# First layer of a fused eight-stage network: x also loaded transposed, key-value columns of the input projection first, small loads merged, products of zeros ahead on TensorE

### Which function is being tuned?

```python
h = rms_norm(x, attn_norm)            # x: 256 x 1024
proj = h @ w_in                       # 1024 x 704: 384 for q, 256 for kv, 64 for the rotary key
cq, ckv, k_pe = split(proj, [384, 640])
q  = rms_norm(cq,  q_a_norm)  @ w_uq  # 384 -> 8 heads
kv = rms_norm(ckv, kv_a_norm) @ w_ukv # 256 -> 8 heads
# relative bias of a later stage: rel_bias_table[bucket(pos_q - pos_k)]
```

### What was edited?

x comes in twice: once row-major as before (now only for the norm and the residual), once transposed by the host's layout (`c_xT`, four transfers of two 128-row blocks). The 16 transposes on TensorE go. Chunk 0 comes as two transfers and is split in two halves; TensorE uses its first 128 rows as soon as these are split. Columns 352 to 703 of the projection (the key-value part) are computed before columns 0 to 351, chunks 2 and 3 are interleaved by halves, and scaling, squares and norms are done separately for key-value and query. The 20 small transfers become three, laid out by the host, and one for the constants. Chunk 1 is issued before the small transfers and chunk 2 right behind them. TensorE starts with 26 products of zeros with 256 columns into a bank that is overwritten later. The orders of the MLA stage on TensorE, ScalarE and VectorE are rearranged to suit.

```diff
-        PAIRS = {C0[s_] - 1 for s_ in ("mlp0", "moba", "mlp1", "gdn")} | {C0["fox"] + 1}
+        PAIRS = {3, C0["fox"] + 1} | {C0[s_] - 1 for s_ in ("mlp0", "moba", "mlp1", "gdn")}
...
+            def warm(n):
+                L.wait_ge(s_z0, 1)
+                for _ in range(n):
+                    mm(P[4][:, 0:T], spread[:, 0:128], spread[:, :], True)
...
# TensorE
-            turn_x("mla", 0)
-            turn_x("mla", 1)
-            turn_x("mla", 2)
-            turn_x("mla", 3)
-            to(4, 0)
-            bias_mm(0)
+            warm(26)
+            to(3, 2)
             turn_c(0)
             turn_c(1)
+            to(4, 2)
             turn_c(2)
             turn_c(3)
             turn_c(4)
-            to(6, 2)
-            kpe_T()
+            to(5, 0)
+            bias_mm(0)
+            to(7, 2)
+            bias_mm(1)
+            bias_mm(2)
             to(7, 3)
...
# ScalarE
+            def hi_first():
+                L.wait_ge(s_r0, 16)
+                act(whi[0][:, 0:704], raw[0][:, 0:704], ACT.Copy).then_inc(s_h0, 1)
+            def xhi_first(j2):
+                L.wait_ge(s_c0, 16)
+                L.wait_ge(*XT_IN[j2])
+                for j in (2 * j2, 2 * j2 + 1):
+                    ins = act(xh[:, j, :], xT[:, j, :], ACT.Copy, scale=C("attn0", j))
+                ins.then_inc(s_xhi, 1)
...
-            hi(0)
-            xhi("mla", 0)
-            xhi("mla", 1)
-            xhi("mla", 2)
-            xhi("mla", 3)
+            hi_first()
+            hi_second()
+            xhi_first(0)
+            xhi_first(1)
             hi(1)
             hi(2)
+            rope_sin()
+            table("natural_log_exp_and_others")
+            xhi_first(2)
+            xhi_first(3)
             squares("mla")
             hi(3)
+            rsq("mla_x")
             hi(4)
-            rope_sin()
-            table("natural_log_exp_and_others")
-            rsq("mla_x")
-            proj_scale()
-            hi(5)
+            proj_scale(1)
+            ckv_squares()
...
# VectorE
-            lo(0)
-            xlo("mla", 0)
-            xlo("mla", 1)
-            xlo("mla", 2)
+            lo_first()
+            lo_second()
+            xlo_first(0)
+            read_positions()
+            rope_angle()
+            xlo_first(1)
             lo(1)
-            read_positions()
+            lo(2)
             bias_table()
-            xlo("mla", 3)
-            lo(2)
-            rope_angle()
+            xlo_first(2)
+            xlo_first(3)
+            rope_cos()
+            picks()
             mean_x("mla")
-            gain("mla")
             lo(3)
...
# transfers
             first_in()
-            load(0)
+            xT_in(0)
+            load_first()
+            load(1)
+            xT_in(1)
+            small_in()
+            load(2)
+            xT_in(2)
+            xT_in(3)
             x_in(0)
             x_in(1)
-            load(1)
-            small_in()
-            tables_in()
-            load(2)
             load(3)
+            constants_in()
             load(4)
```

More of the change, by code:

```diff
@@ L214, in rsq_tiles @@
             return [tile_(n) for _ in range(own)]
-        s_c0, s_xin, s_in, s_pr, s_pn, s_out = sem("s_c0"), [sem("s_xin0"), sem("s_xin1")], sem("s_in"), sem("s_pr"), sem("s_pn"), sem("s_out")
+        s_c0, s_xin, s_in, s_pr, s_pn, s_out = (sem(n) for n in ("s_c0", "s_xin", "s_in", "s_pr", "s_pn", "s_out"))
+        s_xT, s_r0, s_h0, s_l0 = [sem(f"s_xT{i}") for i in range(3)], sem("s_r0"), sem("s_h0"), sem("s_l0")
+        XT_IN = [(s_xT[0], 16), (s_xT[1], 16), (s_xT[2], 32), (s_xT[2], 32)]
         s_raw = [sem(f"s_raw{i}") for i in range(RING)]
-        o_pe, o_act, o_dve, o_pool = sem("o_pe"), sem("o_act"), sem("o_dve"), sem("o_pool")
-        s_hi, s_lod, s_lop, s_w = sem("s_hi"), sem("s_lod"), sem("s_lop"), sem("s_w")
+        o_pe, o_act, o_dve = sem("o_pe"), sem("o_act"), sem("o_dve")
+        s_hi, s_lod, s_w = sem("s_hi"), sem("s_lod"), sem("s_w")
         s_xt, s_xhi, s_xlo, s_res, s_ssq = sem("s_xt"), sem("s_xhi"), sem("s_xlo"), sem("s_res"), sem("s_ssq")
@@ L280, in done_before @@
             return full(C0[stage] - 1)
[L282 to L285, removed]
+        LO = [(s_lod, c + 1) for c in range(NC)]
         def wv(buf, c):
@@ L514, in quarter @@
                 wh, wl = wk(whi, c), wk(wlo, c)
-                if q == (1 if kind == "uq" else 0):
+                if c == 0 and q == 0:
+                    L.wait_ge(s_l0, 1)
+                elif q == (1 if kind == "uq" else 0):
                     if kind == "pw" and stage[:3] == "mlp":
@@ L520, in quarter @@
                 tok = None
-                if kind == "in":
-                    t, ch = q // 2, q % 2
+                if kind == "in" and c == 0:
+                    k, t = q // 2, q % 2
+                    if k == 1:
+                        L.wait_ge(*LO[0])
+                    s = slice(128 * t, 128 * t + 128)
+                    x_ready(stage, 0)
+                    for ch in range(2):
+                        b = t + 2 * (1 - ch)
+                        if k == 0:
+                            take(b, s_prj_a if t == 0 else s_prj_d, 2 - ch)
+                        a = 352 * ch
+                        tok = mm3(P[b][:, 0:352], xh[:, k, s], xl[:, k, s], wh[:, k, a:a + 352], wl[:, k, a:a + 352],
+                                  k == 0)
+                elif kind == "in":
+                    t, ch = q % 2, 1 - q // 2
                     a, n = 352 * ch, 352
                     s = slice(128 * t, 128 * t + 128)
-                    b = 2 * t + ch
-                    if c == 0:
-                        take(b, s_prj_a if t == 0 else s_prj_d, ch + 1)
+                    b = t + 2 * (1 - ch)
                     x_ready(stage, d["k0"] // 2)
@@ L530, in quarter @@
                         tok = mm3(P[b][:, 0:n], xh[:, d["k0"] + k, s], xl[:, d["k0"] + k, s], wh[:, k, a:a + n],
-                                  wl[:, k, a:a + n], c == 0 and k == 0)
+                                  wl[:, k, a:a + n], False)
                 elif kind == "kv":
@@ L656, in to @@
                     at[0] += 1
+            def warm(n):
+                L.wait_ge(s_z0, 1)
+                for _ in range(n):
+                    mm(P[4][:, 0:T], spread[:, 0:128], spread[:, :], True)
             def turn_x(stage, j2):
                 k = XROUND[stage]
[L661 to L665, removed]
+                L.wait_ge(s_res, 2 * (k - 1) + j2 // 2 + 1)
                 if stage[:3] == "mlp":
@@ L1027, in tensor_program @@
             to(9, 2)
+            turn_p("mla", 0)
+            to(10, 0)
+            turn_p("mla", 1)
             qp_T(1)
-            turn_p("mla", 0)
-            turn_p("mla", 1)
-            score_pair(1)
             value("mla", 0)
             value("mla", 1)
-            to(10, 3)
+            score_pair(1)
             k_T(1, 0)
             k_T(1, 1)
+            to(10, 1)
             q_T(2)
+            to(10, 2)
             qp_T(2)
-            to(11, 0)
-            turn_p("mla", 2)
+            to(10, 3)
             q_T(3)
             score_pair(2)
+            turn_p("mla", 2)
             turn_p("mla", 3)
+            to(11, 0)
             qp_T(3)
@@ L1418, in squares @@
                 if stage == "mla":
-                    for ch in range(2):
-                        L.wait_ge(s_xin[ch], 16)
+                    L.wait_ge(s_xin, 32)
                 else:
@@ L1513, in rope_sin, with proj_scale @@
                 act(rt[5], rt[2], ACT.Sin, scale=0.5).then_inc(s_sin, 1)
-            def proj_scale():
+            def proj_scale(ch):
                 L.wait_ge(s_rs, RSQ["mla_x"] + 1)
-                L.wait_ge(s_w, half(3))
-                for ch, (a, n) in enumerate(((0, 352), (352, 352))):
-                    act(projS[:, 0, a:a + n], P[ch][:, 0:n], ACT.Copy, scale=r0[:, 0:1]).then_inc(s_prj_a, 1)
+                L.wait_ge(s_w, half(3) if ch == 1 else full(3))
+                a = 352 * ch
+                act(projS[:, 0, a:a + 352], P[2 * (1 - ch)][:, 0:352], ACT.Copy, scale=r0[:, 0:1]).then_inc(s_prj_a, 1)
             def c_hi(i):
@@ L1524, in c_hi, with ckv_squares, cq_squares @@
                 g = C("qa", j) if j < 3 else C("kva", j - 3)
-                act(xh[:, j, :], P[bank["c", j]][:, 0:256], ACT.Copy, scale=g).then_inc(s_ph, 1)
-            def c_squares():
+                act(xh[:, i, :], P[bank["c", j]][:, 0:256], ACT.Copy, scale=g).then_inc(s_ph, 1)
+            def ckv_squares():
+                L.wait_ge(s_prj_a, 1)
+                L.wait_ge(s_prj_d, 1)
+                for t in range(2):
+                    for i, (a, n, j) in enumerate(((384, 256, 256 * t), (640, 64, 512 + 64 * t))):
+                        ins = act(view(A_SQ + j, n), projS[:, t, a:a + n], ACT.Square,
+                                  accum_out=ssm[:, 2 + 2 * i + t:3 + 2 * i + t])
+                ins.then_inc(s_csq, 1)
+            def cq_squares():
```

(90 more changed lines are left out.)

155 lines of the change are left out of this document (80 added, 75 removed).

### What does the profiler show before the change?

The page is one execution under the profiler, slowest core; times in us unless marked ns, Lnnn a source line. Parts: engine busy times, 40 slices in busy tenths (PEclk is TensorE's granted clock), DMA queues, the critical chain, the costliest instruction groups (busy, mean ns, idle before and its releaser), DMA issues.

```text
span 903.9 us, 13084 instructions
## 1 busy us (share of the span) xinstructions
PE 883.7 (98%) x5254; PEld 769.2 (85%) x5254; DVE 632.8 (70%) x1039; ACT 524.1 (58%) x848; POOL 43.3 (5%) x72
## 2 busy tenths in 40 slices
PE   6999999999999999999999999999999999999997
PEld 6887888888888888888888888999998997898885
DVE  5986686755666576656656656679899867676774
ACT  5889453444444686736444434466556755838782
POOL 0063000000000000000000000000014310000000
PEclk9999999999999999999999999999999999999999
DMA  7451446535653543446564655454251211654511
GB/s 264 144 184 50 142 185 253 187 140 186 231 188 141 186 140 141 143 143 236 180 229 141 233 186 180 148 188 153 82 186 47 107 58 50 230 188 163 179 55 47
DMA packets 61677, 142.67 MB, mean 158 GB/s; under 512 B 5296, under 2 KB 7344, under 8 KB 61616
## 3 DMA queue, kind: packets, MB, share of 16 engines
q1 hardware_dynamic: 61616, 141.83, 45.5%
HBM read 140.77 MB, written 1.05 MB: 157 GB/s over the span
## 4 chain that ended last, share of the span: by engine, by line
PE 92%; DVE 2%; ACT 2%; SPq 1%; POOL 1%; issue 1%; DMA 0%; DVEq 0%; ACTq 0%; POOLq 0%
PE ps L494 88%; PE ps L502 4%; ACT arena L1383 1%; SPq L3627 1%; ACT whi L1383 1%; POOL arena L3540 1%; DMA raw<-mla_w_in_dram 0%; DVE wlo L2319 0%; DVE arena_r L2319 0%; DVE X L2319 0%; DVE sub L2319 0%; ACT xhl L1383 0%; DVE st L2325 0%; DVE X L2325 0%; DVE st L2319 0%
## 5 line engine op out<-in xcount | busy, mean ns | idle before, releaser
L2319 DVE TENSOR_TENSOR wlo<-raw,whi 128x2048 fp32r<-128x2048 f32 (+3 forms) x136 | 299.7, 2211 | 126.7 <-ACT whi L1383 126.5
L1383 ACT ACTIVATE whi<-raw 128x2048 fp32r<-128x2048 f32 (+3 forms) x136 | 250.7, 1852 | 159.9 <-PE ps L494 145.4
L494 PE MATMUL ps<-xhl,whi 128*128 128x512 f32 (+3 forms) x928 | 216.1, 345 | 0.0
L494 PE MATMUL ps<-whi,xhl 128*128 128x512 f32 (+2 forms) x528 | 167.1, 385 | 2.7 <-DVE xhl L2325 1.4
L494 PE MATMUL ps<-whi,oth 128*128 128x512 f32 x416 | 164.8, 396 | 0.0
L494 PEld LDWEIGHTS ps<-xhl,whi 128*128 128x128 f32 (+2 forms) x928 | 150.8, 187 | 14.4 <-DVE xhl L2325 0.8
L494 PE MATMUL ps<-whi,otl 128*128 128x512 f32 x416 | 162.5, 391 | 0.0
L494 PE MATMUL ps<-wlo,oth 128*128 128x512 f32 x416 | 162.2, 390 | 0.0
L494 PE MATMUL ps<-xhl,wlo 128*128 128x256 f32 x720 | 140.1, 281 | 0.0
L494 PEld LDWEIGHTS ps<-xhl,wlo 128*128 128x128 f32 x720 | 116.7, 187 | 11.2
L494 PEld LDWEIGHTS ps<-whi,xhl 128*128 128x128 f32 x528 | 98.5, 189 | 20.0 <-DVE wlo L2319 3.5
(11 more groups left out here) (145 smaller groups left out, 828.5 us busy)
## 6 DMA issues: line engine op xcount, KB each, us to landing
raw<-mlp_w_in_dram SPq DMA_DIRECT2D x32, 1024.0 KB, 5.2
raw<-mlp_w_out_dram SPq DMA_DIRECT2D x32, 1024.0 KB, 4.9
raw<-gdn_w_in_dram SPq DMA_DIRECT2D x16, 1024.0 KB, 5.3
raw<-moba_w_qkv_dram SPq DMA_DIRECT2D x12, 1024.0 KB, 5.2
raw<-kv_w_dram SPq DMA_DIRECT2D x8, 1024.0 KB, 5.3
raw<-fox_w_in_dram SPq DMA_DIRECT2D x8, 1024.0 KB, 5.2
raw<-mla_w_o_dram SPq DMA_DIRECT2D x4, 1024.0 KB, 5.5
raw<-moba_w_o_dram SPq DMA_DIRECT2D x4, 1024.0 KB, 6.0
```

What stands on the lines that cost most here:

```text
L494: return eng.matmul(o, l, r, start=start, stop=True, skip_group_check=True)
L1383: return eng.activation(o, i, f, **kw)
L2319: return eng.tensor_tensor(o, a, b, f)
```

### How long did it take before?

| | |
|---|---|
| time, median of three (lowest to highest) | 905.86 us (905.46 to 905.97) |
| profiled execution: own time | 905.68 us |
| profiled execution: span | 903.9 us |
| TensorE matmul (PE) busy | 883.7 us, 98% |
| VectorE (DVE) busy | 632.8 us, 70% |
| ScalarE (ACT) busy | 524.1 us, 58% |
| HBM traffic | 157 GB/s over the span |

### What was predicted before the run?

TensorE, 98% busy, was taken to bound the kernel; its idle and slow time in the first 60 us could yield up to 5.5 us, less 3, plus perhaps 0.5: 3 us won, so 902.8 us, range 899.0 to 906.0 us.

### Faster or slower?

The kernel needs nearly the same time, 0.22% less.

| | before | after |
|---|---|---|
| time, median (lowest to highest) | 905.76 us (905.43 to 906.31, 18 runs) | 903.88 us (903.36 to 904.43, 18 runs) |
| ratio to before, 95% interval | | 0.9978 (0.9972 to 0.9985) |
| profiled execution: own time, span | 905.68 us, 903.9 us | 904.29 us, 902.5 us |
| first matmul of the projection | 10.89 us | 10.04 us |
| last matmul of the projection | 27.81 us | 29.98 us |

The account below looks back on a forecast made before the run.

Parts of the forecast that it names:

- faster as the likeliest case: Whole kernel: faster by over 0.2% at 0.68, against within 0.2% at 0.23 and slower at 0.09.
- First matmul near 8.5 us, 2.4 us won: Start of the projection: without the transposes, needing only chunk 0 and a quarter of x, first matmul moves from 10.89 us.
- Plus 1.0 us if the zeros already bring the fast rate: Start of the projection: products of zeros spare the slow start of matmuls (0.64 us each, then 0.32 us), 1.0 us won.
- The ordering can hide the 0.7 and 0.7 us: Around the projection's transposes: ordering by key-value columns can hide two TensorE waits of 0.7 us each.
- Chunk 1 near 14.5 us, 2 us idle, as VectorE waits for the positions: Projection: VectorE does positions and rotary angles before chunk 1's split; TensorE, done with chunk 0 at 12.5 us, idles 2 us.
- The third and fourth chunks may cost another 1 us: Projection: these chunks come behind the loads of x and its squares, giving back perhaps 1 us.
- Perhaps 0.5 us more from the rearranged attention: Attention of the first stage: its new order perhaps wins 0.5 us on top of 2.5 us.
- Nothing later is idle enough to swallow it: Rest of the kernel: no later idle time absorbs the 3 us won at the front.
- The sum: First 60 us: up to 5.5 us won, less 3 given back, leaves 2.5, plus perhaps 0.5: 3 us.
- The other side: TensorE waits 2 us at each of chunks 1, 2, 3; attention waits for GpSimd: 907.5 us; slower 0.09.

### Why was the prediction right, and where it missed?

The time forecast was 902.8 us in a range of 899.0 to 906.0 us, with faster as the likeliest case; 903.88 us was measured, 1.9 us won where 3 us were forecast. The direction held, and a good part of the way to it did not.

**The main cause.** The gain comes from the order in which the three busy engines do the first stage, and not from the earlier first matmul. It has two parts. In front of the first chunk of `w_uq` (chunk 5) the waits of 0.7, 0.7 and 0.5 us that stood behind the projection are filled with work; though the projection's last matmul comes at 29.98 us instead of 27.81 us, chunk 5 starts at 36.97 us instead of 37.60 us. Behind it, from chunk 5 to the transposes for the first MLP, TensorE needs 66.9 us instead of 67.6 us, with the new order of the attention. Neither part makes the gain alone. With the old order of the attention put back, the changed kernel took 905.45 us, 0.6 us under the kernel before instead of 1.9 us: TensorE needed 68.4 us for the same stretch, 1.1 us of it lost at one place, where VectorE stood 1.19 us for ScalarE's roots of a norm. In the kernel before, the new order alone gave 905.72 us, a difference that the runs cannot tell from none. How the part in front of chunk 5 divides among the split of the projection, the merged transfers and x in two layouts is not shown.

**"First matmul near 8.5 us, 2.4 us won": mis-sized, and it did not matter.** It came at 10.04 us, 0.85 us earlier than before. ScalarE began on chunk 0 at 6.09 us (6.13 us before), although it waited for half the data: between 2 and 5 us the transfers moved about 190 GB/s, later 400 GB/s. From there the two halves, the split of x and VectorE's low parts took another 4 us, one after the other. With the first matmul held back to 11.54 us, later than before the change, the kernel still took 904.08 us, since TensorE then skipped both waits for chunks.

**"Plus 1.0 us if the zeros already bring the fast rate": wrong.** The zeros ran from 1.19 to 6.99 us, TensorE stood for 3.06 us, and the matmuls from 10.04 to about 13.4 us were slow, with a granted clock of 0.50 from 11 to 13 us. That is a longer slow stretch of real work than the 1.2 us of the kernel before, whose transposes ran up to the first matmul: 11 matmuls started 0.29 us apart instead of 0.16 us, which costs about 1.5 us, where four slow ones cost about 0.6 us before (and not the 1.0 us that the prediction took). So the term of 1.0 us won was in fact 0.9 us lost. Without the zeros the stretch was 5.5 us long, and the time 903.73 us, the same. With them it is 3.3 us long; what makes them worthless is that TensorE would only wait for chunk 1 in the time that they save. With the first matmul held back to 4.51 us behind the zeros, the slow stretch was 5.6 us long, and nothing of their effect was left.

**"The ordering can hide the 0.7 and 0.7 us": right.** Both of these waits of TensorE, in front of the transposes of the projection and behind them, are gone, and a third of 0.5 us with them.

**"Chunk 1 near 14.5 us, 2 us idle, as VectorE waits for the positions": right in kind, 16.81 us and 1.15 us in size; but another order does not win it back.** VectorE did wait for the positions, 2.30 us. With chunk 1 split ahead of the positions and angles, the wait went and the kernel took 906.78 us, 2.9 us more. The trace shows 0.7 us of that: ScalarE then waited 1.38 us for the angles and TensorE 2.50 us for chunk 3. The rest goes with a lower mean clock (0.993) in executions that were not traced. With chunk 3 moved up as well it took 905.87 us: chunk 3 started 1.5 us sooner, and TensorE waited 1.15 and 1.05 us around the transposes of the projection instead.

**"The third and fourth chunks may cost another 1 us": right.** TensorE waited 1.00 us for the fourth.

**"Perhaps 0.5 us more from the rearranged attention": too small, and with no row behind it.** From chunk 5 to the MLP 0.7 us are gone, and with the old order put back the changed kernel loses 1.2 to 1.6 us.

**"Nothing later is idle enough to swallow it": right.** From the transposes for the first MLP to the end of the span it is 798.7 us before and after.

**The sum.** The parts won were added to 5.5 us, but 2.4, 1.0, 0.7 and 0.7 are 4.8. By the traces the part in front of chunk 5 comes to 0.85 us from the earlier start, 0.9 us lost at the slow rate, 1.9 us of waits filled, and 1.3 us given back (2.15 us at the two chunks, against 0.87 us at one before), about 0.6 us, where 2.5 us were forecast. That 1.9 us were measured all the same, near the 3 us forecast, is in part luck: the cost at the chunks was put at 3 us and was smaller, the attention brought more than its 0.5 us, and a range of 7 us had room for no gain at all.

**The other side.** The prediction's worst case had waits at each chunk and in the attention, at 907.5 us. Three other orders of the same work (chunk 1 ahead, chunks 1 and 3 ahead, the projection not split) took 905.87 to 907.09 us, so the way to that side was short.

**What stays open.** How much of the gain belongs to the split of the projection alone. Without it the changed kernel took 907.09 us, but that includes a wait of 1.93 us at chunk 7, which came with regrouping the norms. How large the lead at chunk 5 is: traces with the same orders in front of it differ by 0.6 to 0.7 us. Where the clock fell in the longer executions of the run with chunk 1 ahead was not traced. The converse, merged transfers in the kernel before with nothing else changed, was not tried.

### What carries over to other kernels?

Where TensorE, VectorE and ScalarE are all nearly full, an earlier first matmul and shorter waits at the front can be gone again a few microseconds later: take the gain from a point behind the stage (here the transposes for the MLP), not from the first matmul. An order on one engine is tuned to the orders on the others. The old order of the attention fitted the old start, and cost 1.1 us at one place with the new start, which does the bias products that had stood there earlier. Three moves that looked free in the row of one engine (chunk 1 ahead, chunks 1 and 3 ahead, chunk 2 fetched sooner) cost 1.3 to 2.9 us; in the traces a transfer or a short operation on another engine was then waited for in its place. Products of zeros were worth nothing here, as the time they saved was one in which TensorE would have waited for the next chunk.

### What did the runs show of the hardware?

- The granted clock of the profile can read 1.00 while matmuls start as far apart as at 0.50. In the kernel before, matmuls of 352 columns started 0.29 us apart up to 12.1 us, with 1.00 in the column; later ones started 0.16 us apart. Without the zeros the same held from 9.71 to 15.2 us. In the changed kernel the same distance of 0.29 us stands beside 0.50. In the traces of these starts the column reads 0.50 only where TensorE had been busy and had stood (3.06 us after the zeros). The distance between starts is the safer measure.
- A wait can cost more than its length, and its length alone does not tell whether it will. After the 1.93 us at chunk 7, in the run without the split of the projection, the clock read 0.50 from 46 to 49 us, and matmuls of 512 columns went at 0.43 us each instead of 0.23 us. After waits of 2.76 us (the kernel before with chunk 2 fetched sooner) and 2.50 us (chunk 1 ahead) the traced executions stayed at 1.00. Of the first of these kernels nine executions took about 907.2 us at a mean clock of 0.998 or 0.999, and two 910.3 us at 0.995 and 0.994; where the clock fell in those two was not traced. The waits of 1.15 and 1.00 us of the changed kernel left the clock at 1.00.
